# Hybrid decoder step: page numbers read ahead of a segment, and ScalarE issues a quarter of the last two segments' pages

## The chip, the cores and the metric

The kernel runs on one core of a Trainium2 chip. The metric is the device time of one execution in microseconds (us), the median of several timed runs. TensorE (PE) multiplies and transposes, VectorE (DVE) and ScalarE (ACT) work on elements, GpSimd (POOL) and SyncE (SP) here mostly issue DMAs. A DMA is issued by an engine's instruction stream and carried out by 16 DMA engines shared by all.

## The reference

One layer of a decoder for 1024 prompt tokens, 16 meta tokens and 8 sequences that decode 4 tokens each: an input projection, retention and latent attention side by side, an output projection and a gated convolutional FFN. What the change touches is the attention of the decoding sequences over their past of 2048 positions, which lies in pages of 128 positions scattered over a pool:

```python
past_kv = cache_kv_latent[l][page_table].reshape(DB, past_len, KV_LORA)
past_pe = cache_k_rope[l][page_table].reshape(DB, past_len, QK_ROPE)
o_lat = mla_attend(q_lat, q_pe, ((past_kv, past_pe, past_mask), (c_kv, k_pe, self_mask)))
```

`mla_attend` scores each query against latent (256 wide) and rotary part (64 wide) of each key, takes a softmax over all keys, and sums the latents with it. The page table has 8 rows (sequences) of 16 page numbers.

## The kernel before

The layer runs in stages: input projection, retention, prompt attention, decode attention (`decode_attention`), output projection with FFN. Each stage is a block in which every engine has its own written-out instruction stream; the streams meet only by semaphores, so an engine does its work strictly in the order in which the code lists it.

The decode attention takes 8 sequences in two groups g of GB = 4 ("batches" b in the code) and the 16 pages of each in two halves of SEGP = 8. That gives four **segments** s = 0 to 3 (s = 2 g + half). A segment is 8 pages p for each of 4 batches, 32 page loads of two DMAs each: the latent part (128x256, 128 KB) and the rope part (128x64, 32 KB). Two slots of room exist (s % 2), so segment s may load a page only after segment s - 2 has finished with the same place: the semaphore `out_done` counts pages weighed, and the loaders wait for (s - 2) * 8 + p + 1.

`Pages.load` reads a page's number from the table in SBUF into a register (`value_load`, L1385: a TENSOR_LOAD and two register instructions) and then issues the two DMAs with it (L1387). Of each page SyncE loads batches 0 and 1 (0 to 2 where p is 3) and GpSimd the rest (`share`): 17 and 15 a segment. The first six pages of segment 0 are loaded in the stage before.

Two pages make a **unit** u = 0 to 3. TensorE's stream, per segment: transpose a unit of keys into PSUM (`turn`, L1717, six fills of four transposes into three banks in turn, after `wait_unit` has seen all of its DMAs land), and behind it score the unit before (`score`, L1739). ScalarE (L1540) and VectorE (L1586) copy every other fill out of PSUM into `keys_turned`; fill n waits until fill n - 3 has been copied out. Between units come, for the segment before: at u = 0 its last score, with its own tokens for s odd; at u = 1 the softmax's exponentials on ScalarE and the transposes of the probabilities (`probs`, L1725); at u = 2 the weighing with the latents (`weigh`, L1778), which raises `out_done` page by page; at u = 3, for s odd, the closing products of a group (`close`, L1787, L1794), from which ScalarE takes `heads_hi`.

SyncE's stream after segment 0 goes through segments 1 to 3, page by page, and after each segment s for which s - 1 is odd (s = 2 here) waits for `out_done` of s * 8 and reloads `own_b` (L1504, the group's own values). At the end it waits for 24 pages and issues the first part of `w_out` (L1868). GpSimd goes through the same segments without that reload.

Of the kernel before, what the change touches and what calls it, by code (L numbers as in the profile page):

```python
# [45 lines left out]
NPAGE = PAST // PAGE  # L46
# [1296 lines left out]
GB = 4  # L1343
QR = 32
SEGP = 8
HALVES = NPAGE // SEGP
UP2 = 2
UNITS = SEGP // UP2
SEGS = (DEC_B // GB) * HALVES
EARLY = 6  # L1350
PAGE_KV = GB * KVL
PAGE_W = GB * (KVL + RO)
# [3 lines left out]
class Pages:  # L1356


    def __init__(self, kit, x, page_sb):
        self.kit, self.x, self.page_sb = kit, x, page_sb  # L1360

        self.kv, self.pe = [[], []], [[], []]
        self.table = kit.sem("page_table_in")

        self.unit_in = {k: [[kit.sem(f"unit_{k}{s}_{u}") for u in range(UNITS)] for s in range(2)]
                        for k in ("sync", "pool")}

# [10 lines left out]

    def load(self, eng, s, p, batches, issuer):

        latents, ropes = self.x["cache_kv_latent"], self.x["cache_k_rope"]
        g, half = divmod(s, HALVES)
# [8 lines left out]
    def share(p):  # L1391

        return 3 if p % 8 == 3 else 2

    def load_sync(self, sp, s, p):
        self.load(sp, s, p, range(self.share(p)), "sync")

    def load_pool(self, pool, s, p):
        self.load(pool, s, p, range(self.share(p), GB), "pool")

    def wait_unit(self, eng, s, u):

        mine = sum(self.share(p) for p in range(u * UP2, (u + 1) * UP2))
        eng.wait_ge(self.unit_in["sync"][s % 2][u], (s // 2 + 1) * 2 * 16 * mine)
        eng.wait_ge(self.unit_in["pool"][s % 2][u], (s // 2 + 1) * 2 * 16 * (GB * UP2 - mine))


def decode_attention(kit, t, x, spill, ident, pages, keys_turned, w_uk, w_uv, qn_s, qp_s, mh, ml, room):
# [4 lines left out]
    with ExitStack() as c:  # L1413
# [80 lines left out]
        with nc.Block() as block:  # L1494
            @block.sync
            def _(sp):
# [22 lines left out]
            def _(pool):  # L1519
# [11 lines left out]
                for s in range(1, SEGS):  # L1531
                    for p in range(SEGP):
                        if s >= 2:
                            pool.wait_ge(S["out_done"], (s - 2) * SEGP + p + 1)
                        pages.load_pool(pool, s, p)

            @block.scalar
            def _(act):
# [7 lines left out]
                def exp_part(s):  # L1546
# [20 lines left out]
                for s in range(SEGS + 1):  # L1567
                    for u in range(UNITS):
# [1668 lines left out]
```

## Time and profile before

| | us |
|---|---|
| timed runs, median of 3 (lowest, highest) | 1570.84 (1568.0, 1571.12) |
| the profiled execution | 1564.77 |
| its span, first to last instruction | 1563.0 |
| decode attention in it, from the first key transposes to the last closing product | 591.1 to 716.5 |

| engine | busy us over the span | share |
|---|---|---|
| TensorE, matmul | 1468.2 | 94% |
| VectorE | 805.1 | 52% |
| ScalarE | 590.6 | 38% |
| GpSimd | 400.7 | 26% |

TensorE is busy nearly everywhere; in the decode attention it stands idle more often than elsewhere, and its granted clock falls there for short stretches. The profile shows, for an instruction that stood idle, for how long and what ended the idleness. "Issue" there means that no semaphore event explains the wait. A time between a DMA's issue and its landing is taken from the issue instruction's start to the last semaphore update.

### The profile page before, as it was taken

Reading aid. Unit: us, or ns where it says so; the run is one execution under the profiler, and the core shown is the slowest. Engines: PE = TensorE matmul, PEld = TensorE weight load, DVE = VectorE, ACT = ScalarE, POOL = GpSimd, SP = SyncE. Lnnn points to the kernel's source line nnn. Section 1 sums busy time; section 2 is a strip of 40 time slices with the busy share of each in tenths; the row PEclk is TensorE's granted clock in tenths of the full one; section 3 lists DMA queues with packets and bytes.
Section 4 is the critical chain, followed back from the end, with each engine's and each line's share of the span. In section 5 each row is a group of like instructions: output and inputs, shape, how many; then the busy total and the mean of one; then the engine's idle time right before and its main releaser. Section 6 shows DMA issues by size and latency. Waiting matters only on the chain. (4 is left out here: it accounts for less than half of the span.)

```text
span 1563.0 us, 26508 instructions
## 1 busy us (share of the span) xinstructions
PE 1468.2 (94%) x9613; PEld 1249.5 (80%) x9613; DVE 805.1 (52%) x1462; ACT 590.6 (38%) x1263; POOL 400.7 (26%) x524
## 2 busy tenths in 40 slices
PE   5999999899989988878999999999999999999997
PEld 5997877676867866556888989999999999787786
DVE  4512200054456644333149565566556665698877
ACT  5420111123433333222045444454444544544454
POOL 3136530040030005524001543444444442000000
PEclk9999999998989999987999999999999999999999
DMA  6421223433330005553231323332233324855764
GB/s 231 157 94 50 101 104 112 140 113 112 104 107 5 1 7 166 163 163 96 83 124 57 108 72 105 107 91 81 82 107 107 107 75 167 282 196 160 250 219 172
DMA packets 143247, 186.79 MB, mean 120 GB/s; under 512 B 22899, under 2 KB 89700, under 8 KB 142966
## 3 DMA queue, kind: packets, MB, share of 16 engines
q1 hardware_dynamic: 137294, 174.37, 34.6%
q0 software_dynamic: 4800, 9.84, 2.3%
q10 hardware_dynamic: 1056, 1.31, 0.3%
q8 instruction: 58, 0.95, 0.3%
q14 instruction: 39, 0.32, 0.1%
HBM read 149.25 MB, written 36.19 MB: 119 GB/s over the span
## 5 line engine op out<-in xcount | busy, mean ns | idle before, releaser
L2916 PE MATMUL p_ff<-s_xh,s_ff_rhi 128*128 128x266 f32 x608 | 176.7, 291 | 13.0 <-DVE s_ff_u L2714 10.2
L2916 PE MATMUL p_ff<-s_ff_th,s_ff_rhi 128*128 128x266 f32 x640 | 184.6, 288 | 0.8 <-ACT s_ff_u L2501 0.5
L2918 PE MATMUL p_ff<-s_ff_tl,s_ff_rhi 128*128 128x266 f32 x640 | 183.2, 286 | 0.0
L2919 PE MATMUL p_ff<-s_ff_th,s_ff_rlo 128*128 128x266 f32 x640 | 183.2, 286 | 0.0
L2918 PE MATMUL p_ff<-s_xl,s_ff_rhi 128*128 128x266 f32 x608 | 175.0, 288 | 0.0
L2919 PE MATMUL p_ff<-s_xh,s_ff_rlo 128*128 128x266 f32 x608 | 175.0, 288 | 0.0
L118 PE MATMUL p_ip<-s_ip_hi,s_xh 128*128 128x512 f32 (+2 forms) x400 | 149.1, 373 | 1.4 <-DVE s_xl L216 1.4
L120 PE MATMUL p_ip<-s_ip_hi,s_xl 128*128 128x512 f32 (+2 forms) x400 | 148.3, 371 | 0.0
L119 PE MATMUL p_ip<-s_ip_lo,s_xh 128*128 128x512 f32 (+2 forms) x400 | 148.1, 370 | 0.0
L2916 PEld LDWEIGHTS p_ff<-s_xh,s_ff_rhi 128*128 128x128 f32 x608 | 116.0, 191 | 23.5 <-DVE s_ff_rlo L2688 11.7
L3021 PE MATMUL p_ff<-s_fd_wh,s_fd_ah 128*128 128x512 f32 x308 | 121.7, 395 | 5.5 <-DVE s_fd_wl L2795 4.3
L2916 PEld LDWEIGHTS p_ff<-s_ff_th,s_ff_rhi 128*128 128x128 f32 x640 | 121.0, 189 | 2.7 <-issue 1.5
L2918 PEld LDWEIGHTS p_ff<-s_ff_tl,s_ff_rhi 128*128 128x128 f32 x640 | 121.2, 189 | 0.0
L2919 PEld LDWEIGHTS p_ff<-s_ff_th,s_ff_rlo 128*128 128x128 f32 x640 | 121.1, 189 | 0.0
L3023 PE MATMUL p_ff<-s_fd_wh,s_fd_al 128*128 128x512 f32 x308 | 120.0, 390 | 0.0
L3022 PE MATMUL p_ff<-s_fd_wl,s_fd_ah 128*128 128x512 f32 x308 | 119.9, 389 | 0.0
L2919 PEld LDWEIGHTS p_ff<-s_xh,s_ff_rlo 128*128 128x128 f32 x608 | 116.2, 191 | 0.0
L2918 PEld LDWEIGHTS p_ff<-s_xl,s_ff_rhi 128*128 128x128 f32 x608 | 115.9, 191 | 0.0
L2688 DVE TENSOR_TENSOR s_ff_rlo<-s_ff_scr,s_ff_rhi 128x512 fp32r<-128x512 f32 x60 | 49.2, 820 | 105.9 <-ACT s_ff_rhi L2473 105.8
L118 PEld LDWEIGHTS p_ip<-s_ip_hi,s_xh 128*128 128x128 f32 x400 | 76.1, 190 | 14.4 <-DVE s_xl L216 1.8
L423 POOL TENSOR_TENSOR s_ip_lo<-s_ip_raw,s_ip_hi 128x512 fp32r<-128x512 f32 (+2 forms) x48 | 58.0, 1214 | 114.7 <-ACT s_ip_hi L462 114.7
L119 PEld LDWEIGHTS p_ip<-s_ip_lo,s_xh 128*128 128x128 f32 x400 | 76.1, 190 | 11.2
(312 smaller groups left out, 3139.4 us busy)
## 6 DMA issues: line engine op xcount, KB each, us to landing
s_ff_raw<-in_w_up SPq DMA_DIRECT2D x44, 512.0 KB, 4.6
s_fd_lanes<-in_w_down SPq DMA_DIRECT2D x77, 256.0 KB, 3.6
s_fd_lanes<-a_rows SPq DMA_DIRECT2D x66, 256.0 KB, 3.4
a_rows<-s_ff_cv SPq DMA_DIRECT2D x22, 512.0 KB, 3.0
s_ff_scr<-in_w_down SPq DMA_DIRECT2D x11, 1024.0 KB, 6.1
s_ip_raw<-in_w_in SPq DMA_DIRECT2D x4, 2048.0 KB, 8.9
s_pages<-in_cache_kv_latent SPq DMA_DIRECT2D x60, 128.0 KB, 2.1
s_pages<-in_cache_kv_latent POOLq DMA_DIRECT2D x52, 128.0 KB, 2.4
```

The costliest lines, as they stand in the source:

```text
L118: pe.matmul(out, hi_w, hi_x, start=first, stop=False)
L119: pe.matmul(out, hi_w, lo_x, start=False, stop=False)
L120: return pe.matmul(out, lo_w, hi_x, start=False, stop=last)
L423: pool.tensor_tensor(w_lo[:, g % 2, k, 0:w], w_raw[:, k, 0:w], w_hi[:, g % 2, k, 0:w].bitcast(F32), ALU.subtract).then_inc(lo_split, 1)
L2688: dve.tensor_tensor(rlo[:, s, :], split_source(n, p), rhi[:, s, :].bitcast(F32), ALU.subtract).then_inc(S["lo"], 1)
L2916: pe.matmul(out, rhi[:, s, ks_], hi_cols(k), start=first and k == 0, stop=False, skip_group_check=True)
L2918: pe.matmul(out, rhi[:, s, ks_], lo_cols(k), start=False, stop=False, skip_group_check=True)
L2919: mm = pe.matmul(out, rlo[:, s, ks_], hi_cols(k), start=False, stop=last and k == 3, skip_group_check=True)
L3021: pe.matmul(out, ah[:, r, ts], wh[:, r, :], start=first, stop=False, skip_group_check=True)
L3022: pe.matmul(out, ah[:, r, ts], wl[:, r, :], start=False, stop=False, skip_group_check=True)
L3023: return pe.matmul(out, al[:, r, ts], wh[:, r, :], start=False, stop=last, skip_group_check=True)
```

## The change

Three things.

- SyncE and GpSimd read all page numbers of a segment into registers (AHEAD = 8 pages) before they issue any of its DMAs, in segments 1 to 3. The wait for `out_done` moves behind the reads, to each page's DMAs.
- In segments 2 and 3 batch 3 of every page goes to ScalarE; SyncE has batches 0 and 1, GpSimd batch 2: 16, 8 and 8 batches. ScalarE reads each number just before it issues (`load_act`), in two halves of four pages (`page_part`): the first after its copies of unit 3 of the segment before (and after `heads_hi`), the second after its copies of unit 0 of the segment.
- `wait_unit` counts the landings of all three issuers.

```diff
-    def load(self, eng, s, p, batches, issuer):
+    def number(self, eng, s, p, b):
+        g, half = divmod(s, HALVES)
+        at = (GB * g + b) * NPAGE + half * SEGP + p
+        return eng.value_load(self.page_sb[0:1, at:at + 1], min_val=0, max_val=self.x["cache_kv_latent"].shape[1] - 1)
...
+    def load(self, eng, s, p, batches, issuer, numbers=None):
...
-        for b in batches:
-            at = (GB * g + b) * NPAGE + half * SEGP + p
-            page = eng.value_load(self.page_sb[0:1, at:at + 1], min_val=0, max_val=latents.shape[1] - 1)
+        for i, b in enumerate(batches):
+            page = numbers[i] if numbers else self.number(eng, s, p, b)
...
-        return 3 if p % 8 == 3 else 2
...
+        if s >= 2:
+            return {"sync": range(0, 2), "pool": range(2, 3), "act": range(3, 4)}
+        n = 3 if p % 8 == 3 else 2
+        return {"sync": range(0, n), "pool": range(n, GB), "act": range(0)}
...
                 for s in range(1, SEGS):
-                    for p in range(SEGP):
-                        if s >= 2:
-                            sp.wait_ge(S["out_done"], (s - 2) * SEGP + p + 1)
-                        pages.load_sync(sp, s, p)
+                    for p0 in range(0, SEGP, AHEAD):
+                        numbers = pages.numbers_sync(sp, s, range(p0, p0 + AHEAD))
+                        for p in range(p0, p0 + AHEAD):
+                            if s >= 2:
+                                sp.wait_ge(S["out_done"], (s - 2) * SEGP + p + 1)
+                            pages.load_sync(sp, s, p, numbers[p])
...
+                def page_part(s, half):
+                    for p in range(half * SEGP // 2, (half + 1) * SEGP // 2):
+                        act.wait_ge(S["out_done"], (s - 2) * SEGP + p + 1)
+                        pages.load_act(act, s, p)
...
                         if u == 3 and s and has_own(s - 1):
                             heads_hi((s - 1) // HALVES)
+                        if u == 3 and 1 <= s < SEGS - 1:
+                            page_part(s + 1, 0)
+                        if u == 0 and 2 <= s < SEGS:
+                            page_part(s, 1)
```

GpSimd's loop changes as SyncE's does.

On SyncE, at the border between segments 1 and 2, the rows before are these (ISA rows set or test registers; `s_pages` is the pages' room):

```order
L1387 DMA s_pages<-in_cache_kv_latent 128x256
L1387 ISA
L1387 DMA s_pages<-in_cache_k_rope 128x64
L1385 TENSOR_LOAD s_page_table [waits da_out_done]
L1385 ISA x2
L1387 ISA
L1387 DMA s_pages<-in_cache_kv_latent 128x256
```

And of the change, where the wait for the same semaphore appears under the name of an earlier one that had its number:

```order
L1398 DMA s_pages<-in_cache_k_rope 128x64
L1384 TENSOR_LOAD s_page_table
L1384 ISA x2
L1384 TENSOR_LOAD s_page_table
L1384 ISA x2
...
L1398 ISA [waits ip_w_loaded]
L1398 DMA s_pages<-in_cache_kv_latent 128x256
L1398 ISA
L1398 DMA s_pages<-in_cache_k_rope 128x64
```

The wait has moved from the first read to the first DMA, and 16 reads stand in front of it in place of one.

On ScalarE, between the copies of unit 0 of segment 2 and those of unit 1, the rows before are:

```order
L1540 ACTIVATE s_keys_turned<-p_da_turn 128x512 [waits da_scored,da_filled] x2
L1540 ACTIVATE s_keys_turned<-p_da_turn 64x512 [waits da_scored,da_filled]
L1540 ACTIVATE s_keys_turned<-p_da_turn 128x512 [waits da_scored,da_filled] x2
L1540 ACTIVATE s_keys_turned<-p_da_turn 64x512 [waits da_scored,da_filled]
L1550 ACTIVATE s_da_p,s_da_sm<-p_da_score,s_da_mx 128x1024 [waits da_filled,da_max_d]
```

And of the change, with the first of four batches shown:

```order
L1563 ACTIVATE s_keys_turned<-p_da_turn 64x512 [waits da_scored,da_filled]
L1384 TENSOR_LOAD s_page_table [waits ip_w_loaded]
L1384 ISA x2
L1398 ISA
L1398 DMA s_pages<-in_cache_kv_latent 128x256
L1398 ISA
L1398 DMA s_pages<-in_cache_k_rope 128x64
...
L1563 ACTIVATE s_keys_turned<-p_da_turn 128x512 [waits da_scored,da_filled] x2
L1563 ACTIVATE s_keys_turned<-p_da_turn 64x512 [waits da_scored,da_filled]
L1573 ACTIVATE s_da_p,s_da_sm<-p_da_score,s_da_mx 128x1024 [waits da_filled,da_max_d]
```

Four reads and eight DMA issues now stand between the copies of two neighbouring units.

## Rows read from the trace of the kernel before

**Rows 1.** TensorE's waits in 580 to 730 us: total, times, longest.
```profile
PE p_da_turn L1717 <- DMA s_pages<-in_cache_k_rope: 8.4, 4, 3.5
```
**Rows 2.** TensorE in order of time, decode attention: start, us, engine, line, idle before.
```profile
613.10 2.00 PE L1717 MATMUL p_da_turn<-s_ident,s_pages 128*128 128x128 f32 x16
...
633.29 2.91 PE L1717 MATMUL p_da_turn<-s_ident,s_pages 128*128 128x128 f32 x24 [1.96 <-issue]
...
641.66 4.51 PE L1717 MATMUL p_da_turn<-s_ident,s_pages 128*128 128x128 f32 x24 [3.48 <-DMA s_pages<-in_cache_k_rope]
646.09 1.07 PE L1739 MATMUL p_da_score<-s_keys_turned,s_da_qlat 128*32 128x256 f32 x16
...
647.92 1.09 PE L1725 MATMUL p_da_turn<-s_ident,s_da_p 128*128 128x128 f32 x8 [0.20 <-ACT s_da_p L1555]
...
663.75 1.96 PE L1794 MATMUL p_da_misc<-s_da_olf,s_w_uv 128*128 128x16 f32 x16 [0.52 <-DVE s_da_olf L1653]
668.17 4.97 PE L1717 MATMUL p_da_turn<-s_ident,s_pages 128*128 128x128 f32 x24 [2.47 <-DMA s_pages<-in_cache_k_rope]
...
680.69 1.09 PE L1725 MATMUL p_da_turn<-s_ident,s_da_p 128*128 128x128 f32 x8 [0.30 <-ACT s_da_sm L1558]
683.08 2.97 PE L1717 MATMUL p_da_turn<-s_ident,s_pages 128*128 128x128 f32 x24 [1.29 <-DMA s_pages<-in_cache_k_rope]
```
**Rows 3.** Stretches: us, PE, PEld, DVE, ACT, POOL busy (x), PEclk, DMA, GB/s.
```profile
641.70:646.00 4.30, 4.30 (x24) 4.12 (x24) 1.38 (x2) 1.43 (x3) 2.37 (x6) 0.60 0.75 214
...
633.30:636.10 2.80, 2.80 (x24) 2.47 (x24) 1.38 (x2) 1.49 (x3) 1.61 (x3) 1.00 0.74 224
```
**Rows 4.** SyncE in order of time: its DMA issues, segments 1 to 3.
```profile
592.26 0.36 SPq L1387 DMA_DIRECT2D s_pages<-in_cache_kv_latent  x1
...
594.42 0.33 SPq L1387 DMA_DIRECT2D s_pages<-in_cache_k_rope  x1
595.51 0.34 SPq L1387 DMA_DIRECT2D s_pages<-in_cache_kv_latent  x1
596.03 0.33 SPq L1387 DMA_DIRECT2D s_pages<-in_cache_k_rope  x1
...
620.34 0.33 SPq L1387 DMA_DIRECT2D s_pages<-in_cache_k_rope  x1
624.65 0.34 SPq L1387 DMA_DIRECT2D s_pages<-in_cache_kv_latent  x1
...
630.03 0.33 SPq L1387 DMA_DIRECT2D s_pages<-in_cache_k_rope  x1
...
658.24 0.32 SPq L1504 DMA_DIRECT2D s_da_own_b<-z_kv  x1
659.53 0.35 SPq L1387 DMA_DIRECT2D s_pages<-in_cache_kv_latent  x1
```
**Rows 5.** Instructions of line 1385 on SyncE: duration in ns, min/median/max.
```profile
L1385 SPq TENSOR_LOAD <-s_page_table x68: 263/269/516, 446.5 to 685.9; - x68
L1385 SPq FUSED_REGOPS  x68: 152/152/189, 447.0 to 686.2; - x68
```
**Rows 6.** Rope transfers in 580 to 700 us: from issue to landing.
```profile
DMA to landing us min/median/max: 1.7/2.3/3.4
```
**Rows 7.** ScalarE in order of time, segments 1 to 3: start, us, line.
```profile
629.36 0.59 ACT L1540 ACTIVATE s_keys_turned<-p_da_turn 64x512 f32<-64x512 f32 x1 [0.38 <-PE p_da_turn L1717]
...
665.74 0.22 ACT L1540 ACTIVATE s_xh<-p_da_misc 128x64 fp32r<-128x64 f32 x1 [3.82 <-PE p_da_misc L1794]
...
673.18 0.59 ACT L1540 ACTIVATE s_keys_turned<-p_da_turn 64x512 f32<-64x512 f32 x1 [0.70 <-PE p_da_turn L1717]
```
**Rows 8.** GpSimd in order of time, its first batch of segment 2.
```profile
625.12 0.54 POOL L1387 DMA_DIRECT2D s_pages<-in_cache_kv_latent  x1 [8.17 <-PE p_da_misc L1778]
```
**Rows 9.** DMA issues for the input projection's weights, by line: ns, min/median/max.
```profile
L391 SPq DMA_DIRECT2D s_ip_raw<-in_w_in x5: 383/383/403, 19.6 to 204.6; - x5
...
L450 ACTq DMA_DIRECT2D s_ip_raw<-in_w_in x2: 466/496/526, 0.9 to 1.4; - x2
```

More of the change, by code:

```diff
@@ L1350 @@
 EARLY = 6
+AHEAD = SEGP
 PAGE_KV = GB * KVL
@@ L1365, in __init__ @@
         self.unit_in = {k: [[kit.sem(f"unit_{k}{s}_{u}") for u in range(UNITS)] for s in range(2)]
-                        for k in ("sync", "pool")}
+                        for k in ("sync", "pool", "act")}
     def add_room(self, slot, room, n):
@@ L1377, in load_table, with numbers_sync, numbers_pool @@
                      ).then_inc(self.table, 16)
-    def load(self, eng, s, p, batches, issuer):
+    def number(self, eng, s, p, b):
+        g, half = divmod(s, HALVES)
+        at = (GB * g + b) * NPAGE + half * SEGP + p
+        return eng.value_load(self.page_sb[0:1, at:at + 1], min_val=0, max_val=self.x["cache_kv_latent"].shape[1] - 1)
+    def numbers_sync(self, sp, s, ps):
+        return {p: [self.number(sp, s, p, b) for b in self.share(s, p)["sync"]] for p in ps}
+    def numbers_pool(self, pool, s, ps):
+        return {p: [self.number(pool, s, p, b) for b in self.share(s, p)["pool"]] for p in ps}
+    def load(self, eng, s, p, batches, issuer, numbers=None):
         latents, ropes = self.x["cache_kv_latent"], self.x["cache_k_rope"]
-        g, half = divmod(s, HALVES)
-        for b in batches:
-            at = (GB * g + b) * NPAGE + half * SEGP + p
-            page = eng.value_load(self.page_sb[0:1, at:at + 1], min_val=0, max_val=latents.shape[1] - 1)
+        for i, b in enumerate(batches):
+            page = numbers[i] if numbers else self.number(eng, s, p, b)
             for cache, dst in ((latents, self.kv), (ropes, self.pe)):
@@ L1390, in share, with load_sync, load_pool, load_act @@
     @staticmethod
-    def share(p):
-        return 3 if p % 8 == 3 else 2
[L1395 to L1399, printed above, removed]
-    def wait_unit(self, eng, s, u):
-        mine = sum(self.share(p) for p in range(u * UP2, (u + 1) * UP2))
-        eng.wait_ge(self.unit_in["sync"][s % 2][u], (s // 2 + 1) * 2 * 16 * mine)
-        eng.wait_ge(self.unit_in["pool"][s % 2][u], (s // 2 + 1) * 2 * 16 * (GB * UP2 - mine))
+    def share(s, p):
+        if s >= 2:
+            return {"sync": range(0, 2), "pool": range(2, 3), "act": range(3, 4)}
+        n = 3 if p % 8 == 3 else 2
+        return {"sync": range(0, n), "pool": range(n, GB), "act": range(0)}
+    def load_sync(self, sp, s, p, numbers=None):
+        self.load(sp, s, p, self.share(s, p)["sync"], "sync", numbers)
+    def load_pool(self, pool, s, p, numbers=None):
+        self.load(pool, s, p, self.share(s, p)["pool"], "pool", numbers)
+    def load_act(self, act, s, p):
+        self.load(act, s, p, self.share(s, p)["act"], "act")
+    def wait_unit(self, eng, s, u):
+        for issuer in ("sync", "pool", "act"):
+            n = sum(len(self.share(a, p)[issuer]) for a in range(s % 2, s + 1, 2)
+                    for p in range(u * UP2, (u + 1) * UP2))
+            if n:
+                eng.wait_ge(self.unit_in[issuer][s % 2][u], 2 * 16 * n)
 def decode_attention(kit, t, x, spill, ident, pages, keys_turned, w_uk, w_uv, qn_s, qp_s, mh, ml, room):
@@ L1531, in _ @@
                 for s in range(1, SEGS):
[L1532 to L1535, printed above, removed]
+                    for p0 in range(0, SEGP, AHEAD):
+                        numbers = pages.numbers_pool(pool, s, range(p0, p0 + AHEAD))
+                        for p in range(p0, p0 + AHEAD):
+                            if s >= 2:
+                                pool.wait_ge(S["out_done"], (s - 2) * SEGP + p + 1)
+                            pages.load_pool(pool, s, p, numbers[p])
             @block.scalar
```

## The prediction

> **What bounds the kernel now.** I first looked for the wait that the change can touch. The change lies wholly in the decode attention, so I read TensorE's waits over that stage: the four largest together, 8.4 us, are waits of the page transposes (L1717) for page transfers [rows 1]. Then I read the same stage in order of time. In segments 2 and 3 the transposes of a unit start late five times: by 1.96, 3.48, 2.47, about 1.15 (8.4 less the other three DMA waits) and 1.29 us, 10.3 us together [rows 1, 2]. The first is labelled "issue" but ends as the unit's last rope transfers land. Two of the waits are followed by a stretch at a lower granted clock, 0.60 of full speed where an undisturbed unit shows 1.00, and there the 24 transposes of a unit take 4.51 and 4.97 us in place of 2.91 [rows 2, 3]: another 3.6 us. So 13.9 us is all that faster pages could give here.
>
> Who paces the pages? SyncE issues one batch (latent and rope of one page) in 1.61 us: 595.51 to 596.03 between its two DMAs, 1.09 to the next pair [rows 4]. Between the rope DMA's end and the next latent DMA lie 0.76 us (1.09 less 0.33), in which the page number is read: a TENSOR_LOAD of 0.269, a register operation of 0.152 and a check [rows 5]. The same preparation before a rope DMA, with no number to read, takes 0.18 us (0.52 less 0.34). So I split a batch into **0.58 us of reading** (0.76 less 0.18) and **1.03 us of issuing** (0.34 + 0.18 + 0.33 + 0.18). A rope transfer lands 2.3 us after its issue in the median, 1.7 to 3.4 in all [rows 6].
>
> **The change, part by part.** Reading ahead removes no instruction from SyncE or GpSimd per batch; it only moves reads to the head of a segment. It gains where an engine would stand idle at that point, and loses where the first unit is what TensorE waits for. ScalarE's share takes one batch in 17 from SyncE and 7 in 15 from GpSimd in segments 2 and 3.
>
> Segment 1. Its first latent DMA, at 592.26 before, moves back by 16 reads, 9.3 us, to 601.5; from there batches go every 1.03 us. The ninth, which ends unit 1, issues its rope at 601.5 + 8 x 1.03 + 0.52 = 610.3 and lands at 612.6, needed at 613.10 [rows 2, 4, 6]; the fourth lands at 607.4, and unit 0 is needed some 4.6 us ahead of 613.10 (a turn of 2.9 and a score of 1.64). Zero, then; at most 1 us if one of SyncE's rare long DMAs falls there. SyncE ends the segment at 620.67 as before (620.34 + 0.33), for it has run the same instructions.
>
> Segment 2. SyncE then stood idle until out_done let it issue at 624.65 [rows 4]. Now it reads 16 numbers first: 16 x 0.58 = 9.3, of which only some 3.4 us lie in that idle time, so the first latent goes out at 630.0 and the fourth rope at 630.0 + 3 x 1.03 + 0.52 = 633.6, against 630.03. It lands at 636.0, where TensorE started at 633.29: 2.7 late, a wait of 4.7 us. ScalarE's first two batches are no later: it starts them as its last copy of the segment before starts, 629.36 [rows 7], and at SyncE's 1.61 us a batch the second rope goes out at 632.2 and lands at 634.5. GpSimd, at 625.12 for its first batch before [rows 8], has one batch a page and read its numbers while idle; it ends none of these waits. After so long a wait I take the slow turn: 636.0 + 4.5 = 640.5, and 2.0 for the scores behind it (638.18, where the wait of 3.48 began, less 636.20), 642.5.
>
> Then **ScalarE is in the way**. Its second four batches stand between its copies of unit 0 and those of unit 1. It gets to them when the last copy of unit 0 starts, which in a slow turn is the turn's end (673.18 against 668.17 + 4.97 [rows 2, 7]): 640.5, and holds until 640.5 + 4 x 1.61 = 646.9. Queued behind them on ScalarE are half of unit 1's copies out of PSUM, and with three banks TensorE stops after three of six fills, at 642.5 + 1.45 = 644.0. It goes on after a copy of 0.6, at 647.5. The wait of 3.5 us brings the low clock again: three fills 2.25 (half of 4.51), until 649.8, and the score behind them, 1.64 at full clock, 2.5 by my estimate from the same ratio. That is 652.3 where the turn of the probabilities started at 647.92: **+4.4 us**. All later page waits of this segment are gone, as the numbers are read and SyncE is ahead from its tenth batch on (9.3 less 3.4, over 0.58 a batch).
>
> Segment 3. Here SyncE first waits for the whole of segment 1's output and issues own_b, at 658.24 before, so none of the reads fall into idle time. Before, the first latent followed at 659.53 after one read; now 15 more reads stand there, 8.7 us: 659.53 + 4.4 + 8.7 = 672.6. The fourth rope goes at 676.2 and lands at 678.5, against a start of 668.17: +10.3. Then a slow turn (4.97) and a score (1.64): 685.1. ScalarE, whose first half fits in before (from 665.74 + 4.4), holds from 683.5 to 689.9; first copy done 690.5, fills 2.25, score 2.5: 695.3, against 680.69: **+14.6**. The next wait, 1.29 at 683.08, is gone: **+13.3 us**. Behind that nothing waits for pages, and the stage's end, the output projection and the FFN move as a whole.
>
> Bounds. What ScalarE needs for a page DMA no row shows. Its two DMAs in the trace took 466 and 526 ns, SyncE's of that tensor about 383 at the median, so up to 0.14 more each, 1.1 us more in each hold: +2.2 at the high end [rows 9]. At the low end, a transfer that costs it nothing on its instruction stream, the two holds vanish, and with them some 4 us each. I take SyncE's cost since the instructions are the same. The Trainium skill, DMA: Bandwidth & Descriptors, "Issuing engines are not separate DMA queues", says that issuing from more engines saves only issue time, usually small beside the transfer. The trace agrees on what is saved and not on its size: 1.03 of issue and 0.58 of reading against 2.3 to landing; by the page the share would give nothing, and by my sum the hold on ScalarE makes it a loss.
>
> **Rivals.** (a) Reads next to each other overlap and cost a quarter, 0.15 us each. Against it: in every read the register operation needs the loaded number, and it starts only once TENSOR_LOAD's 0.27 us are over, so nothing in a series of such triples can overlap. Then SyncE is early, but ScalarE is not: unit 0 of segment 2 waits for ScalarE's second batch, 634.4; slow turn and scores 640.9; hold until 645.3, probabilities at 650.7, +2.8. Segment 3: ScalarE's first half starts at 668.5, lands at 673.6, turn and score 680.2; hold from 678.6 to 685.0, 690.4 at the end: +9.7, less 1.29: **+8.4**, 1579. The Trainium skill, same page, "Latency and other measured facts", gives tensor_load a floor of about 600 ns and says that the compiler unrolls it fourfold to amortize that; no run here shows the amortizing, and the load alone is shorter in the trace, 0.27.
>
> (b) **Faster.** ScalarE's batch costs 1.03 us or less and reads are cheap too. The point from which it decides: unit 0 of segment 2 must land by 633.3, so 629.36 + 2x - 0.4 + 2.3 at most 633.3, x at most 1.0; and SyncE's reads must come under 0.4 us each. Then: turn at 633.3 at full clock, scores 638.2, hold 636.2 to 640.3, probabilities at 644.0, -3.9; in segment 3 ScalarE is last again, turn at 665.8, slow, hold to 674.9, 678.6 at the end, -2.1, less 1.29: **-3.4**, 1567; without any hold up to -13.9, 1557. For it: 10.3 us of waits are really there. Against it: both prices would have to be about half of what SyncE's rows show.
>
> (c) No change: SyncE's reads cost what I say but the low clock does not come and ScalarE's holds are half as long, so that the waits saved about pay: within 3 us.
>
> **How the numbers follow.** The profiled execution took 1564.77 us, its span 1563.0; the median of the timed runs is 1570.84, 6.1 above it. My sum gives 1564.8 + 13.3 = 1578.1 in a profiled execution and 1584 as a median. Chances: the forecast 0.61 (its own range +9 to +18: a long DMA, ScalarE's 2.2, the clock 2 either way), (a) 0.17, (b) 0.14, (c) 0.08. Within 0.2%, 3.1 us, a measurement of this kernel can't tell a change. So faster 0.14, same 0.08, slower 0.78. The range leaves (b) out and takes the rest in: 1568 to 1589.
>
> **What the changed profile would show.** SyncE: two rows of 16 or 17 TENSOR_LOADs, about 0.58 us apart, with no DMA issue for some 9 us behind own_b. TensorE: a wait of 4 to 5 us ahead of segment 2's first unit, one of about 8 ahead of segment 3's, and in unit 1 of each segment a wait of 3 to 4 us for a ScalarE copy in the middle of a turn; no DMA wait in units 2 and 3. ScalarE: 16 batches, 1.61 us apart, in four groups. I am wrong if reads in a row come well under 0.4 us apart, if ScalarE goes on copying while it issues, or if unit 0's wait is under 2 us.

## The result, and the profile after

| | before | changed |
|---|---|---|
| timed runs, median (lowest, highest), us | 1569.42 (1566.87, 1571.12), 4 runs | 1585.06 (1582.1, 1592.76), 4 runs |
| the profiled execution, us | 1564.77 | 1584.91 |
| first key turn to the FFN's first product, us | 591.14 to 719.71: 128.57 | 593.01 to 738.24: 145.23 |

The changed kernel is slower: ratio 1.0116, 95% interval 1.0091 to 1.0142. Of the 20.1 us between the two profiled executions 16.7 lie in the decode attention (145.23 less 128.57), 1.9 before it and 1.6 behind it. I call the time from the first key turn to the FFN's first product **the stage** from here on.

TensorE's waits in the stage, of the changed kernel (total, times, longest), to be read against [rows 1]:

```profile
PE p_da_turn L1749 <- DMA s_pages<-in_cache_k_rope: 17.3, 3, 9.1
PE p_da_turn L1749 <- ACT s_keys_turned L1563: 5.7, 2, 3.2
```

TensorE in order of time; these rows answer to [rows 2]:

```profile
593.01 7.43 PE L1749 MATMUL p_da_turn<-s_ident,s_pages 128*128 128x128 f32 x48 [1.21 <-DVE s_da_qlat L1624]
...
616.92 4.50 PE L1749 MATMUL p_da_turn<-s_ident,s_pages 128*128 128x128 f32 x24 [1.61 <-DMA s_pages<-in_cache_k_rope]
...
628.27 2.80 PE L1810 MATMUL p_da_misc<-s_pages,s_da_pt 128*32 128x256 f32 x48
...
642.91 5.15 PE L1749 MATMUL p_da_turn<-s_ident,s_pages 128*128 128x128 f32 x24 [6.54 <-DMA s_pages<-in_cache_k_rope]
...
649.96 1.53 PE L1749 MATMUL p_da_turn<-s_ident,s_pages 128*128 128x128 f32 x12
...
654.74 2.82 PE L1749 MATMUL p_da_turn<-s_ident,s_pages 128*128 128x128 f32 x12 [3.25 <-ACT s_keys_turned L1563]
...
659.26 1.09 PE L1757 MATMUL p_da_turn<-s_ident,s_da_p 128*128 128x128 f32 x8
...
686.18 5.38 PE L1749 MATMUL p_da_turn<-s_ident,s_pages 128*128 128x128 f32 x24 [9.13 <-DMA s_pages<-in_cache_k_rope]
...
698.69 1.74 PE L1749 MATMUL p_da_turn<-s_ident,s_pages 128*64 128x128 f32 x8 [2.49 <-ACT s_keys_turned L1563]
...
702.82 1.09 PE L1757 MATMUL p_da_turn<-s_ident,s_da_p 128*128 128x128 f32 x8
703.75 3.01 PE L1749 MATMUL p_da_turn<-s_ident,s_pages 128*128 128x128 f32 x24
```

Read it from the top. Unit 1 of segment 1 (616.92) now waits for pages, which it did not before, and the first weighing (628.27) comes 3.2 us later, counted from the first key turn, than in the kernel before:

```profile
591.14 7.15 PE L1717 MATMUL p_da_turn<-s_ident,s_pages 128*128 128x128 f32 x48 [3.87 <-issue]
...
623.23 2.80 PE L1778 MATMUL p_da_misc<-s_pages,s_da_pt 128*32 128x256 f32 x48
```

Unit 0 of segment 2 (642.91) waits 6.54 us, unit 0 of segment 3 (686.18) 9.13 us. In unit 1 of each of these segments the turn stops in the middle for a copy of ScalarE's (654.74 and 698.69). Units 2 and 3 wait for no page any more: 703.75 stands where 683.08 waited 1.29.

SyncE in order of time, its last DMA of segment 1, its first of segment 2 and the fourth rope; then the reload of own_b and the first of segment 3 [compare rows 4]:

```profile
622.01 0.33 SPq L1398 DMA_DIRECT2D s_pages<-in_cache_k_rope  x1
631.34 0.33 SPq L1398 DMA_DIRECT2D s_pages<-in_cache_kv_latent  x1
...
635.32 0.33 SPq L1398 DMA_DIRECT2D s_pages<-in_cache_k_rope  x1
...
669.58 0.32 SPq L1523 DMA_DIRECT2D s_da_own_b<-z_kv  x1
679.46 0.36 SPq L1398 DMA_DIRECT2D s_pages<-in_cache_kv_latent  x1
680.00 0.33 SPq L1398 DMA_DIRECT2D s_pages<-in_cache_k_rope  x1
...
681.03 0.33 SPq L1398 DMA_DIRECT2D s_pages<-in_cache_k_rope  x1
```

Between 622.01 and 631.34, and between 669.58 and 679.46, SyncE issues nothing: it reads 16 numbers, 0.55 us each the first time and 0.59 the second. Behind that it issues a batch every 1.03 us (680.00 to 681.03).

ScalarE in order of time, its last copy of segment 1, the first two of its batches, and the hold of its second four:

```profile
634.40 0.59 ACT L1563 ACTIVATE s_keys_turned<-p_da_turn 64x512 f32<-64x512 f32 x1 [0.38 <-PE p_da_turn L1749]
...
635.31 0.38 ACTq L1398 DMA_DIRECT2D s_pages<-in_cache_kv_latent  x1
635.85 0.61 ACTq L1398 DMA_DIRECT2D s_pages<-in_cache_k_rope  x1
...
638.00 0.34 ACTq L1398 DMA_DIRECT2D s_pages<-in_cache_k_rope  x1
...
647.44 0.59 ACT L1563 ACTIVATE s_keys_turned<-p_da_turn 64x512 f32<-64x512 f32 x1 [1.11 <-PE p_da_turn L1749]
...
654.09 1.08 ACT L1563 ACTIVATE s_keys_turned<-p_da_turn 128x512 f32<-128x512 f32 x2 [6.06 <-issue]
```

From the start of its copy at 647.44 to that of the next at 654.09 lie 6.65 us; TensorE's second half of unit 1 waits for that next copy.

How long the rope transfers took to land, of SyncE (first row) and of ScalarE (second), both issued in 631 to 643 us, against a median of 2.3 in [rows 6]:

```profile
DMA to landing us min/median/max: 2.6/3.9/5.0
DMA to landing us min/median/max: 4.6/4.6/4.8
```

And the stretches in which pages are loaded, by the view of stretches; its columns are those of [rows 3], the last three being the granted clock, the share of the 16 DMA engines and GB/s:

```profile
603.00:617.00 14.00, 12.39 (x138) 8.25 (x137) 7.58 (x11) 4.98 (x9) 12.88 (x25) 1.00 0.88 260
631.00:643.00 12.00, 5.46 (x69) 3.48 (x61) 2.49 (x4) 1.78 (x3) 7.27 (x14) 0.91 0.87 256
```

### The profile page after: what moved, and what is told of

The parts are those of the page before. It is cut to its first block and busy times, and to the rows that moved or that the text cites. A ratio compares the mean times of both kernels' runs of the same rounds, so it can differ in the third digit from the quotient of the medians.

```text
span 1583.1 us, 26520 instructions
## 1 busy us (share of the span) xinstructions
PE 1476.4 (93%) x9613; PEld 1254.6 (79%) x9613; DVE 805.3 (51%) x1462; ACT 590.4 (37%) x1263; POOL 381.5 (24%) x496
```

## The experiments

Each kernel is compared with the kernel before on the same chip. "Relative" times count from the first key turn of the same profile, so that what happened earlier in the layer drops out. Summary first; the theory in the recorded expectations is that of the prediction, with what the changed kernel's trace had added to it (landing times).

| kernel | median us | ratio to before, 95% | stage us |
|---|---|---|---|
| before | 1568.55, 1568.25, 1563.95 (three sets) | 1 | 128.57 |
| changed | 1585.06 | 1.0116 [1.0091, 1.0142] | 145.23 |
| e1 reads ahead alone | 1573.35 | 1.0034 [1.0016, 1.0052] | 135.82 |
| e2 share alone | 1579.95 | 1.0077 [1.0052, 1.0102] | 142.91 |
| e3, e3b second half to GpSimd | 1580.39, 1577.2 | 1.0074 [1.005, 1.0098], 1.0058 [1.0039, 1.0077] | 134.40, 138.92 |
| e4 segment 3's reads ahead of the wait | 1583.72 | 1.0101 [1.0066, 1.0135] | 141.97 |
| e5 segment 1 as before | 1587.78 | 1.0118 [1.0083, 1.0153] | 147.83 |
| e6, e6b reads in idle time, no share | 1558.06, 1559.17 | 0.993 [0.9904, 0.9955], 0.9962 [0.9943, 0.9982] | 117.98, 120.24 |
| e7 own_b after the pages | 1565.02 | 0.9979 [0.9956, 1.0002] | 124.89 |
| e8 as e6, own_b in its place | 1556.13 | 0.9945 [0.9924, 0.9965] | 120.84 |
| e9 as e6, with the share | 1578.04 | 1.0091 [1.006, 1.0121] | 139.02 |

### One half of the change at a time: e1 and e2

e1 is the changed kernel without ScalarE's share:

```diff
-        if s >= 2:
-            return {"sync": range(0, 2), "pool": range(2, 3), "act": range(3, 4)}
...
-                        if u == 3 and 1 <= s < SEGS - 1:
-                            page_part(s + 1, 0)
-                        if u == 0 and 2 <= s < SEGS:
-                            page_part(s, 1)
```

> The change without ScalarE's share: SyncE and GpSimd read a segment's numbers ahead, with 17 and 15 batches as before. My theory (each read costs 0.58 us wherever it stands, transfers bunch after the reads and land later): segment 1's second unit is late as in the changed kernel, probabilities and weighing of segment 0 +3; segment 2's first unit waits some 3 us for SyncE, weighing of segment 1 about +1 in all because units 1 to 3 no longer wait; segment 3's first unit 16 reads late, weighing of segment 2 about +5. Whole: +3 to +5 us against the kernel before. Rival 'the reads cost everything': nearly the changed kernel's loss, +15. Rival 'the share costs everything': no loss or a gain.

Measured: +0.34%, 5.3 us; the stage 7.3 longer. Of e1, TensorE's page waits, and its first units of segments 2 and 3 in order of time:

```profile
PE p_da_turn L1743 <- DMA s_pages<-in_cache_k_rope: 16.6, 4, 10.0
```
```profile
639.14 5.18 PE L1743 MATMUL p_da_turn<-s_ident,s_pages 128*128 128x128 f32 x24 [4.58 <-DMA s_pages<-in_cache_k_rope]
...
679.58 5.38 PE L1743 MATMUL p_da_turn<-s_ident,s_pages 128*128 128x128 f32 x24 [9.99 <-DMA s_pages<-in_cache_k_rope]
```

These two, at the head of a segment, are 14.6 of the 16.6 us; the other two, 0.58 and 1.41 us, stand ahead of units 0 and 1 of segment 1. No copy of ScalarE's is waited for.

e2 keeps the share and reads each number just before its DMAs:

```diff
-                        numbers = pages.numbers_sync(sp, s, range(p0, p0 + AHEAD))
...
-                            pages.load_sync(sp, s, p, numbers[p])
+                            pages.load_sync(sp, s, p)
```

(and the same for GpSimd.)

> The change without reading ahead: each number is read just before its DMAs as in the kernel before, ScalarE still has batch 3 of segments 2 and 3. My theory: segment 1 as before; segment 2's first unit is 2.7 us late, by ScalarE's second batch, then ScalarE holds for some 6.5 us and TensorE waits 3 us in the middle of unit 1's turn; weighing of segment 1 +4.4; segment 3's first unit by ScalarE again, weighing of segment 2 about +10. Whole: +8 to +10 us against before. Rival 'the reads cost everything': within 3 us of before. Rival 'the share costs everything': +15.

Measured: +0.77%, 12 us, somewhat above what was written down; the stage 14.3 longer. Of e2, the same two units and the stops inside unit 1:

```profile
638.66 5.17 PE L1747 MATMUL p_da_turn<-s_ident,s_pages 128*128 128x128 f32 x24 [6.11 <-DMA s_pages<-in_cache_k_rope]
...
650.86 2.82 PE L1747 MATMUL p_da_turn<-s_ident,s_pages 128*128 128x128 f32 x12 [3.60 <-ACT s_keys_turned L1561]
...
679.89 5.04 PE L1747 MATMUL p_da_turn<-s_ident,s_pages 128*128 128x128 f32 x24 [6.88 <-DMA s_pages<-in_cache_k_rope]
```

So each half alone is slower, and the share is the dearer one. Here SyncE is early (its fourth rope of segment 2 goes out at 631.25), yet the first unit of segment 2 waits longer than in e1, and starts at about the same point (relative 46.62, there 47.04): ScalarE issues its second rope of that unit at 633.89, it takes 4.5 us to land, and 638.66 is when the unit starts. So a landing of 4.5 us needs no reading ahead. The halves do not add up: 7.3 and 14.3 make 21.6, the changed kernel has 16.7, since at the head of a segment SyncE's late batch and ScalarE's are waited for at the same time.

### The second hold: e3 and e3b

```diff
-            return {"sync": range(0, 2), "pool": range(2, 3), "act": range(3, 4)}
+            n = 3 if p < SEGP // 2 else 4
+            return {"sync": range(0, 2), "pool": range(2, n), "act": range(n, 4)}
...
-                        if u == 0 and 2 <= s < SEGS:
-                            page_part(s, 1)
```

> The changed kernel, but batch 3 of pages 4 to 7 goes to GpSimd, so ScalarE issues its first four batches only and nothing stands between its copies of units 0 and 1. GpSimd has been idle there for over 20 us. My theory (ScalarE's hold stops TensorE): the two waits of 3.25 and 2.5 us for ScalarE copies go, with the low clock behind them; weighing of segment 1 4 to 5 us earlier than in the changed kernel, weighing of segment 2 about 9 earlier. Whole: about +7 against before, 8 to 9 less than the changed kernel. Rival 'the hold is covered by late pages': no more than 2 us less than the changed kernel.

> The same kernel as in the third experiment, once more, because its executions lay 12 us apart. My theory: the decode stage itself takes +6 to +8 against before in every execution, and the rest of the spread lies elsewhere (stretches of low clock outside the stage): median 1575 to 1580. Rival: ScalarE's first hold alone costs as much as both, and the one profiled execution was a lucky one: the stage takes +12 or more.

In both, the waits for ScalarE's copies inside unit 1 are gone, as expected, and nothing waits for GpSimd's extra batches in units 2 and 3. The stage is 10.8 and 6.3 us shorter than that of the changed kernel, and by the ratios the kernel is 0.42% and 0.58% faster than it, 6.6 and 9.1 us. What was written down for the repeat, a stage of +6 to +8 against before in every execution, missed: it was +5.8 and +10.4 (the median, 1577.2, lies in the range given). The profile of e3 belongs to its fastest run, 9 us below its median. The two profiles of this one kernel differ by 4.5 us in the stage, and the difference is there at the first weighing already (relative 32.59 and 37.21): in e3b units 0 and 1 of segment 1 waited 0.97 and 2.74 for their pages, and unit 1 then turned slowly (4.36 us); in e3 only unit 1 waited, 0.76, and it turned in 2.94. That segment's pages land close to when they are needed once its reads stand ahead of it, so its cost comes and goes from one execution to the next. The two holds together cost some 6 to 11 us by these figures; a closer one these runs don't give.

### Where the reads stand: e4 and e5

e4 reads segment 3's numbers before SyncE waits for the reload of own_b:

```diff
+                early_read = None
...
-                        numbers = pages.numbers_sync(sp, s, range(p0, p0 + AHEAD))
+                        numbers = early_read or pages.numbers_sync(sp, s, range(p0, p0 + AHEAD))
...
                     if has_own(s - 1):
+                        early_read = pages.numbers_sync(sp, s + 1, range(SEGP))
                         sp.wait_ge(S["out_done"], s * SEGP)
```

> The changed kernel, but SyncE reads segment 3's 16 numbers before it waits for segment 1's weighing and reloads own_b, while it is idle anyway. My theory: its first DMA of segment 3 follows own_b by 0.5 us in place of 9.9; then ScalarE's second batch is what unit 0 waits for, so the turn comes only some 4 us earlier than in the changed kernel, and the whole is 3 to 4 us less. Rival 'SyncE's reads are the whole of that wait': 9 us less. Rival 'reads cost nothing there': no difference.

The wait ahead of segment 3 fell from 9.13 to 6.84 and the third weighing came at relative 112.00 in place of 115.25. It did not fall to nothing, because ScalarE's second batch is then the last: its rope goes out at 680.71 and takes 3.8 us to land, and the unit starts at 684.78; SyncE's fourth had gone out at 674.60. In e2, with nothing read ahead at all, the same wait is 6.88. In the time of the whole kernel the gain is not resolved: 1.0101 [1.0066, 1.0135] beside 1.0116 [1.0091, 1.0142].

e5 leaves segment 1 as it was before the change:

```diff
-                        numbers = pages.numbers_sync(sp, s, range(p0, p0 + AHEAD))
+                        numbers = pages.numbers_sync(sp, s, range(p0, p0 + AHEAD)) if s >= 2 else None
```

> The changed kernel, but segment 1 is loaded as in the kernel before, each number read just before its DMAs; segments 2 and 3 as in the change. The changed kernel's trace shows the page transfers of segment 1 landing 3.3 us after issue in the median (4.2 at most) at a DMA share of 0.88, before 2.0 to 2.4 at 0.67. Theory 'bunched transfers land late': landings of segment 1 return to 2.0 to 2.4 us, the wait of 1.6 us in its second unit and the slow turn go, and the weighing of segment 0 comes 3.2 us earlier; all later checkpoints keep that lead: 3 us less than the changed kernel. Rival 'the delay is a matter of the run and not of the order': weighing of segment 0 stays +3.

A miss, and a useful one. In segment 1 there is no page wait any more. The first weighing comes 1.9 us earlier (relative 33.33 for 35.26), not 3.2; the stage's first turn took 8.38 us in this execution, 7.43 in the changed kernel's and 7.15 in the kernel before, which is the rest. Of e5, SyncE's rope landings in 592 to 620 us, and the stretch that answers to 603 to 617 of the changed kernel:

```profile
DMA to landing us min/median/max: 1.8/2.1/3.8
```
```profile
603.00:617.00 14.00, 13.78 (x150) 9.58 (x148) 7.88 (x12) 5.41 (x10) 8.56 (x16) 1.00 0.65 179
```

With the batches spread out again the DMA engines are at 0.65 in place of 0.88, and the ropes land in 2.1 us at the median. The timed runs, at 1.0118 [1.0083, 1.0153], show no gain beside the 1.0116 of the changed kernel, but 3 us are 0.2%, and these intervals are too wide to exclude it. In the profiled execution TensorE waits at the next place, 7.74 us where the changed kernel waits 6.54:

```profile
640.03 5.00 PE L1749 MATMUL p_da_turn<-s_ident,s_pages 128*128 128x128 f32 x24 [7.74 <-DMA s_pages<-in_cache_k_rope]
```

The unit starts at relative 49.17, for 49.90: of the 3.2 us that segment 1 had cost, 0.7 came back. What ends the wait is now SyncE's fourth rope, issued at 635.92 and landing 4.1 us later. In relative time SyncE is late here: its last rope of segment 1 goes out at 31.76 (622.62), in the changed kernel at 29.00 (622.01), in the kernel before at 29.20. It runs the same instructions, but in this execution some of them took long:

```profile
591.50 1.24 SPq L1523 DMA_DIRECT2D s_da_own_b<-z_kv  x1
...
602.39 1.24 SPq L1398 DMA_DIRECT2D s_pages<-in_cache_k_rope  x1
...
613.33 1.57 SPq L1398 DMA_DIRECT2D s_pages<-in_cache_k_rope  x1
```

In the changed kernel the same reload took 0.38 us, and of the ropes one was long (1.35). These account for 2.0 of the 2.8 us. ScalarE's second rope went out at 633.67 and had landed 4.4 us later, at 638.1, 1.9 us before the unit started. So by this trace the unit could have started about 2 us earlier with SyncE on time, an estimate from these rows that no run shows. The stage as a whole is 2.6 us longer than the changed kernel's; that comes behind this point, partly in a longer stop inside unit 1 (3.82 for 3.25), and is within what two executions of one kernel differ by (e3 and e3b). Whether undoing segment 1 gains its 3 us stays open.

### Reads that cost nothing: e7, e6, e6b and e8

If reads cost only where they stand in front of a needed page, they should pay in idle time. e7 first takes a single step from the kernel **before**: own_b is reloaded behind the last pages, not ahead of segment 3's.

```diff
-                    if has_own(s - 1):
-                        sp.wait_ge(S["out_done"], s * SEGP)
-                        own_values(s // HALVES)
+                sp.wait_ge(S["out_done"], 2 * SEGP)
+                own_values(1)
                 sp.wait_ge(S["out_done"], (SEGS - 1) * SEGP)
```

> The kernel before with one move: SyncE reloads own_b after segment 3's pages, so that it no longer waits for the whole weighing of segment 1 before it issues segment 3's first page. My theory: the first latent of segment 3 leaves some 3.5 us earlier, the wait of 2.47 us and its slow turn go, and each later unit's pages are 3.5 us earlier: 3 to 4 us less than before. Rival 'own_b's wait is hidden': no difference.

The stage is 3.7 shorter as expected; the ratio, 0.9979 [0.9956, 1.0002], just fails to exclude no change. e6 does the same, has no share, leaves segment 1 alone, and lets SyncE read segment 2's 17 numbers in the stage before, where it waits anyway, and segment 3's after its last DMA of segment 2:

```diff
+                pages.held = pages.numbers_sync(sp, 2, range(SEGP))
                 for u in range(EARLY // UP2):
...
+                        numbers = pages.held if s == 2 else pages.numbers_sync(sp, s, range(p0, p0 + AHEAD)) if s >= 2 else None
```

> Reading ahead, but only where the engine is idle: SyncE reads segment 2's 17 numbers in the stage before (it idles there for over 100 us), segment 3's between its last DMA of segment 2 and the release of segment 3's first page; own_b is reloaded after segment 3's pages, not before them; GpSimd reads ahead for segments 2 and 3 alone; segment 1 as before; no share for ScalarE (17 and 15 batches). My theory (issue and reading pace the pages, not the DMA engines): batches leave every 1.03 us, the five page waits of the kernel before (10.3 us) and the two slow turns (3.6 us) go: 10 to 14 us less than before, faster by 0.6 to 0.9%. Rival 'the DMA engines are the bound, landings grow to 4 to 5 us': the waits come back in part, 3 to 6 us less than before. Rival 'no gain, another wait takes over': within 2 us.

> The same kernel as e6_reads_in_idle_time again, for a second profiled execution and more times, since the first profile belonged to its slowest run. If its gain is the one I read (five page waits of the attention stage gone but about 2.3 us), the stage from the first key turn to the FFN is 116 to 121 us long again and the ratio 0.990 to 0.996. If it came from the way that profile's stage before it was disturbed, the stage is 123 us or more.

Both sets of runs are faster than the kernel before, by 0.7% and 0.4%; the stage is 117.98 and 120.24 (128.57 before). The repeat's stage lies in the range written down for it; its ratio reaches from 0.9943 to 0.9982, so the gain is nearer to 0.5% than to the 0.7% of the first set: the kernel's own medians agree (1558.06 and 1559.17), it is the kernel before that measured 1568.25 beside the one and 1563.95 beside the other. Of the 10 to 14 us written down, 8 to 11 came in the stage and 5 to 10 in the medians. Of e6, TensorE's page waits in the stage:

```profile
PE p_da_turn L1743 <- DMA s_pages<-in_cache_k_rope: 2.3, 2, 1.6
```

Five page waits of 10.3 us have become two of 2.3 (three of 2.5 in e6b). The DMA engines are nearly full for short stretches, as two of e6 show; below them, the ropes issued in the first:

```profile
645.00:652.00 7.00, 6.25 (x89) 4.45 (x92) 4.63 (x11) 2.69 (x6) 6.13 (x13) 1.00 0.99 296
672.00:680.00 8.00, 7.53 (x60) 5.82 (x60) 3.90 (x6) 2.38 (x4) 6.45 (x12) 0.79 0.96 278
```
```profile
DMA to landing us min/median/max: 3.0/3.4/4.8
```

At a share of 0.99, with two issuers, the ropes land about as fast as in segment 1 of the changed kernel at 0.88 (3.3). At the median, the rival's landings of 4 to 5 us did not come.

e8 asks which part of that the reload's place has. The reload stays where it was; segment 3's numbers are read ahead of its wait (the diff is against e6):

```diff
-                pages.held = pages.numbers_sync(sp, 2, range(SEGP))
+                pages.held = {2: pages.numbers_sync(sp, 2, range(SEGP))}
...
+                        numbers = pages.held.get(s)
...
-                sp.wait_ge(S["out_done"], 2 * SEGP)
-                own_values(1)
+                    if has_own(s - 1):
+                        pages.held[s + 1] = pages.numbers_sync(sp, s + 1, range(SEGP))
+                        sp.wait_ge(S["out_done"], s * SEGP)
+                        own_values(s // HALVES)
```

> As e6_reads_in_idle_time, but the reload of own_b stays ahead of segment 3's pages; segment 3's numbers are read ahead of its wait. This splits that gain between the reads and the reload. Theory: the reload's wait holds the pages of segment 3 as in the kernel before (that move alone gave 3.7 us), so ahead of segment 3's first unit there is a wait of 2 to 2.5 us (0.68 with the reload moved) and a slow turn, and the stage is 3 to 5 us longer than with it moved: 121 to 123 us, ratio 0.995 to 0.997. Rival: with the numbers held beforehand the reload costs only its own 0.5 us, and the stage is within 1 us of 118.

The theory missed here. The wait ahead of segment 3 is 0.80, not 2 to 2.5, and the stage 120.84, within 0.6 of e6b though not within 1 of 118. It has page waits of 4.6 us in all, the longest, 2.40, in unit 1 of segment 2. With nothing left to read behind the wait, the reload costs its own half microsecond (of e8, SyncE):

```profile
656.44 0.32 SPq L1522 DMA_DIRECT2D s_da_own_b<-z_kv  x1
656.95 0.35 SPq L1399 DMA_DIRECT2D s_pages<-in_cache_kv_latent  x1
657.49 0.33 SPq L1399 DMA_DIRECT2D s_pages<-in_cache_k_rope  x1
```

So e7's gain was that of starting slow batches earlier, and e6's comes from the reads (SyncE's and GpSimd's together; they were not tried apart). At 1556.13 us, 0.9945 [0.9924, 0.9965], e8 has the lowest median of all; it can't be told from e6.

### The share with the reads paid for: e9

e9 is e6 with the changed kernel's share for ScalarE, `share` and `page_part` as in the change.

> As e6_reads_in_idle_time, with ScalarE's share as in the changed kernel: batch 3 of every page of segments 2 and 3. This asks whether the share is worth anything once the reads cost nothing. Theory: the hold of 6.6 us in the middle of unit 1's turn comes again in both segments (waits of 2.5 to 3.6 us for ScalarE's copies, each with the low clock behind it), and unit 0 of segment 2 waits for ScalarE's second batch: the stage is 8 to 14 us longer than with no share, 126 to 132 us, ratio 0.998 to 1.002. Rival: a third issuer lets the transfers start earlier and the remaining DMA waits go, so that the stage is no longer than 120 us.

Measured: 1.0091, and a stage 18.8 to 21.0 us longer than without the share, where 8 to 14 was expected; the theory had no wait for ScalarE ahead of segment 3. In the same set of runs that is 1578.04 us against 1559.17 (e6b). Of e9, TensorE:

```profile
644.56 5.17 PE L1749 MATMUL p_da_turn<-s_ident,s_pages 128*128 128x128 f32 x24 [6.20 <-DMA s_pages<-in_cache_k_rope]
...
656.32 2.82 PE L1749 MATMUL p_da_turn<-s_ident,s_pages 128*128 128x128 f32 x12 [3.16 <-ACT s_keys_turned L1563]
...
685.06 5.36 PE L1749 MATMUL p_da_turn<-s_ident,s_pages 128*128 128x128 f32 x24 [6.37 <-DMA s_pages<-in_cache_k_rope]
...
697.42 1.92 PE L1749 MATMUL p_da_turn<-s_ident,s_pages 128*64 128x128 f32 x8 [2.63 <-ACT s_keys_turned L1563]
```

and ScalarE, the second of its batches for each of these first units:

```profile
639.71 0.36 ACTq L1399 DMA_DIRECT2D s_pages<-in_cache_k_rope  x1
...
681.46 0.34 ACTq L1399 DMA_DIRECT2D s_pages<-in_cache_k_rope  x1
```

Its ropes in 625 to 645 us took 4.6 us to land at the median, those in 668 to 686 us 3.2: 639.71 + 4.6 = 644.3 and 681.46 + 3.2 = 684.7, just ahead of the two starts. SyncE had issued its four batches of segment 3's first unit by 672.3 (the fourth rope at 671.96). Here SyncE's reads play no part. The four waits come to 18.4 us (6.20 + 3.16 + 6.37 + 2.63), where e6 and e6b have 2.3 us at these places. The DMA engines were at 0.98 and 283 GB/s in 634 to 645 us. The Trainium skill, DMA: Bandwidth & Descriptors, "Issuing engines are not separate DMA queues", says that transfers run on the same 16 engines whoever issues them; the trace agrees as far as it goes: with a third issuer no first unit of a segment started earlier than in e6 (relative 46.72 and 87.22, there 42.08 and 70.94), though part of that is how late ScalarE gets to its issues.

## Why the prediction was right, and where it was not

**Right as the result goes.** Forecast 1584.0 us (1568 to 1589), measured 1585.06; slower, as the likeliest case said. The increase was forecast at 13.3 us; the medians differ by 15.6, the stage by 16.7, the ratio makes 18.2 (14.3 to 22.3). So the sum was 2 to 5 us short, and the absolute number came nearer than the sum deserved, because the kernel before measured 1569.42 beside it and not 1570.84. Inside the stage two errors partly cancel: at the probabilities of segment 3 the sum was 5.7 us short (relative 109.81, predicted 104.16), and behind them 2.2 us came back that it did not have. That is luck.

**The reads, 0.58 us each and nothing amortised: right.** 622.01 + 0.33 to 631.34 is 9.0 us for 16 reads and the first preparation of 0.18, 0.55 a read; own_b to the first latent is 9.88 us, 0.59 a read, where the sum had 1.29 + 8.7 = 9.99. Rival (a) falls with it. The Trainium skill, DMA: Bandwidth & Descriptors, "Latency and other measured facts", gives a floor of about 600 ns for tensor_load and a fourfold unroll that amortises it. Here the load takes 268 ns at the median and a row of sixteen costs about as much per read as one; no amortising shows.

**ScalarE's price: right.** What no row of before showed was taken from SyncE; its page DMAs took 354 and 342 ns at the median and its loads 288, of the changed kernel by line:

```profile
L1384 ACTq TENSOR_LOAD <-s_page_table x16: 283/288/483, 634.4 to 696.4; - x16
```
```profile
L1398 ACTq DMA_DIRECT2D s_pages<-in_cache_kv_latent x14: 344/354/387, 635.3 to 697.1; - x14
...
L1398 ACTq DMA_DIRECT2D s_pages<-in_cache_k_rope x14: 339/342/685, 635.8 to 697.6; - x14
```

**The holds: right, with the low clock.** From the start of unit 0 to the transposes of the probabilities the sum had 16.3 us in segment 2 (636.0 to 652.3) and 16.8 in segment 3 (678.5 to 695.3); measured 16.35 (642.91 to 659.26) and 16.64 (686.18 to 702.82). In both, the unit behind the long wait turned at a low clock, 5.15 and 5.38 us where 4.5 and 4.97 had been taken. The granted clock in 642.91 to 648.00 is 0.53 and in 686.20 to 691.50 it is 0.50, the lower of the two levels, after TensorE had stood idle for 6.54 and 9.13 us.

**Segment 1, "zero, then": wrong.** I put the reads' 9.3 us against the slack of the first units with a landing of 2.3 us. Segment 1's ropes landed after 3.3 us at the median and up to 4.2 (SyncE, 603 to 617 us), and unit 1 waited 1.61 and turned slowly: its ninth rope went out at relative 19.75, predicted 19.16, and took 4.1 to land. The first weighing came 3.2 us later (relative 35.26 for 32.09). e5 took the wait away; that it won nothing at segment 2's first unit goes back to SyncE's long DMAs in that execution as far as the trace shows.

**Unit 0 of segment 2, +2.7: the step that failed.** SyncE's part was right to 0.2 us: the fourth rope at relative 42.31, predicted 42.46. But the unit waited for ScalarE, of whose batches the prediction says they are "no later". Predicted was its second rope at relative 41.1 (632.2 less 591.14); it went out at 45.0. Of these 3.9 us, 3.2 are segment 1's delay, which moved the copy that ScalarE starts behind, and 0.8 longer issues (3.60 from the copy's start to that rope, 2.84 predicted). Then it took 4.7 us to land where I had put 2.3, and 0.2 us later, at 49.9, the unit started, against 44.9 in the sum: **5.0 us short** (3.9, 2.4 and 0.2, less the 1.5 by which SyncE's landing, 636.0, stood behind ScalarE's, 634.5, in the sum), the same 5.1 still there at the probabilities (relative 66.25, predicted 61.16).

Two terms were mis-sized: the delay of segment 1, put at zero, 3.2 us, and the landing time, by 2.4 us here, which is behind most of the first as well. I took it from a stage in which batches went out every 1.61 us, at a DMA share of 0.62 to 0.66 over the stretches of 12 and 14 us that answer to those above, and used it for one in which three issuers send at 0.87. In segment 1 it is reading ahead that bunches the batches (e5). In segment 2 it is not reading ahead alone: e2, with nothing read ahead, has 4.5 us for the same rope of ScalarE's, and e1, with everything read ahead and no third issuer, 3.6 for SyncE's fourth.

**Segment 3.** Start of its first unit at relative 93.17, predicted 87.36: the 5.1 carried over, and 0.7 for a landing of 3.0. Unlike segment 2, here SyncE was the last, as the sum had it. e4 and e9 show what stood right behind it: with SyncE early, ScalarE's second batch still makes a wait of 6.8 and 6.4.

**The stage's end, "moves as a whole": off by 2.2, the other way.** At unit 2 of segment 3 the delay was 18.8 us (relative 110.74 for 91.94), at the FFN 16.7. The last transposes, weighing and closing products ran at the full clock more often (1.33, 5.82 and 1.96 us for 1.97, 6.10 and 3.31).

**The rivals.** (a), cheap reads, fell; but its other half, ScalarE as the last in both segments, is what e9 shows: the stage 10.5 longer than before, where (a) has +8.4. (b), faster, fell on both its conditions; without ScalarE and with the reads in idle time its "10.3 us of waits are really there" came true, as 8.3 to 10.6 us off the stage. (c) fell.

## What to carry to other kernels

Move work ahead of a loop only to where the engine has idle time: work at the head of a batch delays that batch's first item, and the items behind it were not what anyone waited for. Before an issue is given to an engine with other work in its stream, find what it stands between in that stream: the DMA is late by the work ahead of it, and the work behind it is late by the DMA. And take a landing time from a stretch that is as busy as the change will make it, with the same engines issuing; the share alone did not give it here. In relative time, see whether an engine was late by chance before you read a run as a miss.

## What the runs showed of the hardware

- Sixteen page number reads in a row cost 0.55 to 0.59 us each on SyncE, one by one 0.58.
- The 32 KB rope transfers that followed 128 KB latents landed 2.0 to 2.1 us after SyncE's issue at the median with the DMA share at 0.62 to 0.66. With two issuers and the engines busier that grew to 3.3 or 3.4 and stayed there: 0.88 (260 GB/s, changed kernel), 0.89 (e8), 0.99 (296 GB/s, e6). With three issuers at 0.87 (256 GB/s) it was 3.9 for SyncE's and 4.6 for ScalarE's, in e9 at 0.98 4.0 and 4.6, in e2 over 631 to 640 us at 0.87 3.6 and 4.1, but in e9's segment 3 (668 to 686 us, 0.83) only 3.0 and 3.2. In each of these stretches ScalarE's took longer than SyncE's; why was not tried.
- That bunching lengthens the landing is shown for segment 1 (e5, 0.88 to 0.65 and 3.3 to 2.1 us).
- A single page DMA sometimes took an issuing engine 0.6 to 1.6 us in place of 0.33 (0.61 in ScalarE's first batch above, which delayed both behind it). They can move a whole segment: e5's SyncE was 2.8 us late, mostly by them. What makes these long was not tried.
- After TensorE had stood idle for 6.54 and 9.13 us its granted clock was 0.53 and 0.50 of full speed, at or near the lower of its two levels, and 24 transposes took 5.15 and 5.38 us in place of 2.9.
- Two profiled executions of one kernel differ by 2.3 us (e6, e6b) and 4.5 us (e3, e3b) in the stage, so that a stage length from one trace is good to a few us only.
